# Ending a decoder layer on two 256-column banks instead of one of 512

## The diff under test

The last bank is now tile 1's left half, and it is kept as two accumulators of 256 columns, `d10a` in the bank where `d10` was and `d10b` in the bank that held the product `m7`. Each is filled, added and stored by itself. The order of the banks goes from `d00, d01, d10, d11` to `d00, d01, d11, d10a, d10b`, for both of the last two pairs.

```diff
-    order[1] = [..., "y0b", "m34", "d10"]
+    order[1] = [..., "y0b", "m34", "d10a"]
-    order[3] = [..., "y1b", "m7"]
+    order[3] = [..., "y1b", "m7", "d10b"]
...
+RESULTS = [("d00", 0, 0, BANK), ("d01", 0, BANK, BANK), ("d11", 1, BANK, BANK),
+           ("d10a", 1, 0, HALF_BANK), ("d10b", 1, HALF_BANK, HALF_BANK)]
...
-                for t in range(T):
-                    for n in range(2):
-                        sp.wait_ge(s.y_final, 2 * t + n + 1)
-                        cols_n = slice(n * BANK, (n + 1) * BANK)
-                        sp.dma_start(out[t][:, cols_n], m.y[:, t, cols_n]).then_inc(s.stored, 16)
-                sp.wait_ge(s.stored, 16 * 2 * T)
+                for k, (_, t, at, n) in enumerate(RESULTS):
+                    sp.wait_ge(s.y_final, k + 1)
+                    sp.dma_start(out[t][:, at:at + n], m.y[:, t, at:at + n]).then_inc(s.stored, 16)
+                sp.wait_ge(s.stored, 16 * len(RESULTS))
...
-                def down_bank(p, t, n):
+                def down_bank(p, name, t, start, n):
 
-                    i, use = down_piece(p), U[f"d{t}{n}"]
-                    first = 0 if n else BY_SEVEN
+                    i, use = down_piece(p), U[name]
+                    first = BY_SEVEN if start < BANK else 0
                     for c in range(2):
-                        at = slice(c * D + n * BANK, c * D + (n + 1) * BANK)
-                        done = three_passes(pe, use[:, :], m.hh[:, p % 2, c, own(t)], m.hl[:, p % 2, c, own(t)],
+                        at = slice(c * D + start, c * D + start + n)
+                        done = three_passes(pe, use[:, 0:n], m.hh[:, p % 2, c, own(t)], m.hl[:, p % 2, c, own(t)],
...
-                    for t in range(T):
-                        for n in range(2):
-                            done = down_bank(p, t, n)
+                    for name, t, at, n in RESULTS:
+                        done = down_bank(p, name, t, at, n)
...
-                for t in range(T):
-                    for n in range(2):
-                        use = U[f"d{t}{n}"]
-                        use.wait_full(dve)
-                        yn = m.y[:, t, n * BANK:(n + 1) * BANK]
-                        dve.tensor_tensor(yn, use[:, :], yn, ALU.add).then_inc(s.y_final, 1)
+                for name, t, at, n in RESULTS:
+                    use = U[name]
+                    use.wait_full(dve)
+                    yn = m.y[:, t, at:at + n]
+                    dve.tensor_tensor(yn, use[:, 0:n], yn, ALU.add).then_inc(s.y_final, 1)
```

More of the change, by code:

```diff
@@ L143, in bank_uses @@
     order[0] = ["x1a", "a0", "qT0"] + [f"p{j}" for j in range(0, 12, 2)] + ["y0a", "ry", "m12", "d00"]
-    order[1] = ["x1b", "q1", "qT1"] + [f"p{j}" for j in range(1, 12, 2)] + ["y0b", "m34", "d10"]
+    order[1] = ["x1b", "q1", "qT1"] + [f"p{j}" for j in range(1, 12, 2)] + ["y0b", "m34", "d10a"]
     order[2] = ["x2a", "m0a", "m1a", "kv0", "h1", "pv0", "pv1", "mpv0", "mpv1", "y1a", "m56"]
-    order[3] = ["x2b", "m0b", "m1b", "kv1", "c1", "stat_conv", "stat_attn0", "stat_attn1", "stat_mem0", "stat_mem1", "y1b", "m7"]
+    order[3] = ["x2b", "m0b", "m1b", "kv1", "c1", "stat_conv", "stat_attn0", "stat_attn1", "stat_mem0", "stat_mem1", "y1b", "m7", "d10b"]
     order[4] = ["x0a", "q2", "mqT"] + [f"s{j}" for j in range(0, 12, 2)] + ["attn10", "mem10", "G1", "d01"]
@@ L735, in down_by_seven @@
                         U["d01"].wait_free(pe)
-                    down_bank(p, 0, 1)
+                    down_bank(p, "d01", 0, BANK, BANK)
                     pe.wait_ge(s.hsl_ready, p + 1)
@@ L764, in down_by_seven @@
                         U["d11"].wait_free(pe)
-                    down_bank(p, 1, 1).then_inc(s.piece_used, 1)
+                    down_bank(p, "d11", 1, BANK, BANK).then_inc(s.piece_used, 1)
                 pe.wait_ge(s.ident_in, 16)
```

## The program it belongs to

```python
def swiglu_ffn(xn, w_gate, w_up, w_down):
    return (jax.nn.silu(xn @ w_gate) * (xn @ w_up)) @ w_down

def reference(...):
    for l in range(DEPTH):
        xn = rms_norm(x, norm_mix[l])
        ...
        x = x + swiglu_ffn(rms_norm(x, norm_ffn[l]), w_gate[l], w_up[l], w_down[l])
    return x
```

## The kernel as it stood

| what | value |
|---|---|
| time, median of 3 runs | 308.62 us |
| profiled execution's own span, slowest core | 308.9 us |
| spans of the 8 cores | 305.6 to 308.9 us |
| granted TensorE clock, all cores | 0.999 to 1.000 of full speed |
| TensorE matmuls busy | 297.0 us, 96% |
| VectorE busy | 235.3 us, 76% |
| ScalarE busy | 183.5 us, 59% |
| TensorE's share of the chain that ended last | 87% |

### Profiler output for the unedited kernel

One profiled execution on the slowest core, in us unless ns is written; L12 is line 12 of the kernel. 1 busy time (PEld: TensorE's weight loads), 2 busy tenths in 40 slices (PEclk: granted clock), 3 DMA queues, 4 the chain that ended last, 5 costly groups with the idle time before them and its releaser, 6 DMA issues.

```text
span 308.9 us, 5248 instructions; the slowest of 8 cores (305.6 to 308.9 us)
## 1 busy us (share of the span) xinstructions
PE 297.0 (96%) x2074; PEld 268.3 (87%) x2074; DVE 235.3 (76%) x342; ACT 183.5 (59%) x278; POOL 29.5 (10%) x75
## 2 busy tenths in 40 slices
PE   0999999999999999999999999999999999999995
PEld 0976887898876887999999999999999999999984
DVE  0667974988889388778979696969789796967943
ACT  1647989886899867659355554455462736455300
POOL 1000152005032030071000000000000000000000
PEclk9999999999999999999999999999999999999999
DMA  5999996176004343463565636464546374550003
GB/s 99 278 325 306 330 332 247 33 274 241 0 3 127 147 142 130 142 250 133 186 246 160 249 136 249 160 185 175 198 155 246 136 264 145 201 209 2 0 0 137
DMA packets 9384, 53.90 MB, mean 175 GB/s; under 512 B 1168, under 2 KB 1296, under 8 KB 3600
## 3 DMA queue, kind: packets, MB, share of 16 engines
q1 hardware_dynamic: 9360, 53.58, 50.5%
HBM read 52.52 MB, written 1.05 MB: 173 GB/s over the span
## 4 chain that ended last, share of the span: by engine, by line
PE 87%; DMA 5%; SPq 3%; ACT 2%; POOL 1%; issue 1%; DVE 0%; ACTq 0%; DVEq 0%
PE bank L159 26%; PE bank L161 26%; PE bank L160 26%; DMA weights_raw<-in_pieces 5%; PE bank L581 2%; PE bank L592 2%; SPq L394 2%; PE bank L606 1%; PE bank L436 1%; PE bank L469 1%; PE bank L473 1%; POOL rstd_km L169 1%; PE bank L471 1%; PE bank L619 1%; ACT probs L1010 1%
## 5 line engine op out<-in xcount | busy, mean ns | idle before, releaser
L900 ACT ACTIVATE weights_high<-weights_raw 128x2048 fp32r<-128x2048 f32 x44 | 84.0, 1916 | 61.0 <-PE bank L161 60.0
L1229 DVE TENSOR_TENSOR weights_low<-weights_raw,weights_high 128x2048 fp32r<-128x2048 f32 x44 | 101.1, 2298 | 10.2 <-ACT weights_high L900 10.2
L159 PE MATMUL bank<-y_high,weights_high 128*128 128x256 f32 x352 | 99.2, 282 | 0.0
L161 PE MATMUL bank<-y_high,weights_low 128*128 128x256 f32 x352 | 98.9, 281 | 0.0
L160 PE MATMUL bank<-y_low,weights_high 128*128 128x256 f32 x352 | 98.9, 281 | 0.0
L159 PEld LDWEIGHTS bank<-y_high,weights_high 128*128 128x128 f32 x352 | 66.3, 188 | 0.7 <-issue 0.3
L160 PEld LDWEIGHTS bank<-y_low,weights_high 128*128 128x128 f32 x352 | 66.3, 188 | 0.4
L161 PEld LDWEIGHTS bank<-y_high,weights_low 128*128 128x128 f32 x352 | 66.3, 188 | 0.0
L159 PE MATMUL bank<-weights_high,hid_high 128*128 128x512 f32 (+1 forms) x70 | 25.6, 366 | 0.0
L160 PE MATMUL bank<-weights_low,hid_high 128*128 128x512 f32 (+1 forms) x70 | 25.6, 366 | 0.0
L161 PE MATMUL bank<-weights_high,hid_low 128*128 128x512 f32 (+1 forms) x70 | 25.5, 365 | 0.0
(11 more groups left out here) (251 smaller groups left out, 565.0 us busy)
## 6 DMA issues: line engine op xcount, KB each, us to landing
weights_raw<-in_pieces SPq DMA_DIRECT2D x44, 1024.0 KB, 4.9
weights_raw<-in_pieces SPq DMA_DIRECT2D x8, 256.0 KB, 10.8
mask<-in_masks SPq DMA_DIRECT2D x1, 1536.0 KB, 18.0
mem_rows<-in_mem SPq DMA_DIRECT2D x2, 512.0 KB, 15.6
out<-x_then_y SPq DMA_DIRECT2D x4, 256.0 KB, 2.1
x_then_y<-in_x SPq DMA_DIRECT2D x2, 256.0 KB, 5.8
x_then_y<-in_x SPq DMA_DIRECT2D x1, 512.0 KB, 9.0
halo_rows<-in_x SPq DMA_DIRECT2D x1, 512.0 KB, 9.4
```

What stands on the lines that cost most here:

```text
L159: pe.matmul(out, sh, mh, start=start, stop=False)
L161: return pe.matmul(out, sl, mh, start=False, stop=stop)
L900: act.activation(weights(m.wh, i), m.raw[:, i % RAW_SLOTS, :], ACT.Copy).then_inc(s.high_ready, 1)
L1229: dve.tensor_tensor(weights(m.wl, i), m.raw[:, i % RAW_SLOTS, :], weights(m.wh, i), ALU.subtract).then_inc(s.low_ready, 1)
```

## Measured

The edit hardly moved the run time (+0.32%).

The changed kernel is slower by a third of a per cent: its time over that of the kernel before is 1.0032, with a 95% interval of 1.002 to 1.0044, about 1.0 us. The medians of all runs are 309.84 us (8 runs) and 308.63 us (8 runs). One run of each kernel, in which cores of one die ran at a lower clock, is left out of the ratio, and so are such runs of all kernels further on. Run again unaltered beside the kernel before, it came out the same: 1.003 (1.0014 to 1.0045). Where 0.5 us was to be gained, 1.0 us was lost.

A forecast was written before the change was run, and what follows sets the result against it. TensorE was taken to set the pace up to the last matmul, then a serial tail of about 3.2 us; 0.02 - 0.28 - 0.33 = -0.59 us took 308.62 to 308.03, said as 308.1 us for slower 1 KB rows, range 307.7 to 308.6.

The forecast's parts named there:

- the last store would run free: Tail after the last matmul: the store before moves 128 KB in 0.34 us, issued 0.7 us earlier, so the two shouldn't meet.
- The last store, -0.33 us: End of the tail: of 2.1 us for 256 KB, bytes flow some 0.67 us; half the bytes save 0.33 us.
- TensorE, +0.02 us: Tile 1's left half, last two pairs: 24 matmuls of 256 columns take 2.82 us against 2.80 for 12 of 512.
- The rival of the forecast: Same 24 matmuls, paced by stationary loads at 0.19 us each: +1.76 us, 309.8 us in all; no chance of its own.
- The last add, -0.28 us: VectorE after the last matmul: 256 columns from PSUM take 0.41 us against 0.69; the first half's add hides.

## Afterwards

### Why the prediction was wrong

The change makes the last bank two of 256 columns, each filled, added and stored by itself. Forecast were 308.1 us, with 307.7 to 308.6 as the range, from 308.62: plus 0.02 us on TensorE, minus 0.28 for the shorter last add, minus 0.33 for the last store of half the bytes. Measured was a ratio of 1.0032 (1.002 to 1.0044), 1.0 us slower.

**The main cause of the loss.** The change puts a fifth store behind the fourth, and a page of SyncE's own program code, one packet of 8,192 bytes that SyncE asks for behind its fourth store, now reaches one of the 16 DMA engines ahead of the last store. That engine's 8 rows of the store wait until the page is through. That was so on all sixteen cores of the two profiles of the change. The page's packet took 0.41 to 1.77 us there, and the store landed 2.3 to 3.2 us after its issue, where before it landed after 2.1 to 2.5. Moved forward by some 30 us, by 12 more instructions of SyncE ahead of the stores and with nothing else altered, the page took 0.31 us where no one waited for it, the last store landed after 1.9 to 2.3 us, and the changed kernel was faster than the kernel before: 0.9979 (0.9961 to 0.9997). With 8 instructions, side by side with the unaltered change, the mean core span went from 306.92 to 306.18 us, that is 0.74 us, where the kernel before had 306.51. The same 8 instructions in the kernel before gave 0.17 ± 0.08 us; if they do the same in the change whatever the page does, some 0.57 of the 0.74 us are the page's alone.

The Trainium skill says of this, on the page "Runtime: NRT & Kernel Launch", section "Instruction fetch mechanics", that the "sequencer drives its own DMA queue to fetch the next page while executing the current one", and that the cost of crossing a boundary of 16 KiB is mostly hidden. The first half fits the traces, where queue 8 brings pages of 16,384 bytes and queue 14 pages of 8,192 bytes while the engines work; the second doesn't hold for the last page of the changed kernel, whose shift was worth 0.74 us.

**The step that failed** is that the last store would run free, held up by no other transfer: "the store before it moves its 128 KB in 0.34 us and is issued 0.7 us earlier, so the two shouldn't meet". The two short stores indeed didn't meet: the rows of the first started up to 306.01 us, those of the second from 306.04 on. But only the stores were looked at. The kernel before had the page in plain view: in the DMA view of its last 13 us, the last slice that isn't empty shows 25 GB/s behind the last hump, which in a slice of 0.325 us is 8,100 bytes, the page, after the store had all its bytes out. It cost little there, since the fourth store was the last, and its packets stood ahead of the page. Without the page the store of the quickest core landed 2.62 us behind the last matmul's start, before the change 3.22 (in the mean of the eight cores 2.75 and 3.34). With 0.12 us for the later start that is 0.48 us gained, of 0.61 forecast for the add and the store together; the page took all of it back and more.

**The last store, -0.33 us: right as a mechanism, too large.** Its rows started over 0.48 us instead of 0.78 in the mean of the cores, once the page was out of the way, so the bytes saved 0.30 us. A row of 1,024 bytes took 46 ns, one of 2,048 bytes 86 (medians), so half the bytes took a little more than half the time. But the first row started 0.85 us after the issue instead of 0.80, and from issue to landing the quickest core gained 0.20 us, 1.86 for 2.06.

**TensorE, +0.02 us: right.** The 24 matmuls of 256 columns ran 0.116 to 0.117 us apart. The last starts 0.12 us later than the last of 512 did, and is as much shorter. The rival of the forecast, matmuls paced by the loads of their stationary operand at 0.19 us, did not come.

**The last add, -0.28 us: right in size, partly taken back.** It took 0.42 us for 0.69. But SyncE issued the store 0.087 us after it, and 0.027 us after it once the page was moved. Where the banks were two and the store one, of 256 KB, so that the page stayed behind it, the mean core span fell by 0.36 ± 0.09 us, which is this term within its error (the tail fell by 0.21).

**What was ruled out.** The order of the banks alone: +0.03 ± 0.08 us in the mean core span. TensorE's additional instructions, with one more page of their own: they were in the kernel with one store, which lost nothing (0.9988, 0.9968 to 1.0009). Two short stores in a row: they were in the changed kernel with the page moved too, which took 0.9979 of the time before.

**What stays open.** The slowest core's time lost 1.0 us in the first measurement and 0.9 in the second, the mean core span 0.42 us in the second. A further 0.11 us lies outside the span of the cores (below). The rest, some 0.4 us, has no cause shown. It may be the scatter of the slowest of eight cores, as the time of the kernel before alone ranged from 308.9 to 311.7 us on one chip. In the first measurement only one profile of each kernel can be compared, and there the change's tail is 0.14 us longer; how much of that 1.0 us is the page's was not measured. Nor did the slowest core's time by itself separate the change from the change with 8 instructions more, 1.0030 (1.0014 to 1.0045) and 1.0006 (0.9983 to 1.0029): what is shown of the page is shown by the mean core span and by the packets. That the page is asked for behind the fourth store is inferred from its moment, 1.4 to 2.5 us behind that store's issue in six kernels, and from its shift with SyncE's count of instructions; the request itself is in no row.

### What to carry to other kernels

At the end of a kernel look at all that the DMA engines move, the instruction queues included: one page of code ahead of the last store cost more here, 0.74 us, than the shorter add and the halved store gained together, 0.48 us. Its moment hangs on an engine's count of instructions, so an edit that adds a store or a wait can move it onto the critical path or off it; 8 or 12 idle instructions in a calm stretch put it where nothing waited for it. And where the slowest core is decided by the start, read the mean of the core spans and the tail by itself before you believe a difference of half a microsecond in either direction.

### What the runs showed that was not expected

- The same 8,192 bytes took 0.309 us on every core with the DMA engines nearly idle, 28 us ahead of the last matmul, and 0.41 to 1.77 us at the end of the changed kernel, when each core's stores were being written. Why it takes so much longer there was not tried.
- SyncE seems to be held as well while it asks for the page: with one bank added and stored in halves, the two adds ended 0.33 us apart and the issue of a store takes 0.33 us, but the two short stores went out 0.71 us apart, the second 0.41 us after its add had ended. That kernel was not run with the page moved.
- The time of a run is longer than the longest core span by a steady amount that the kernels don't share: 2.02 to 2.04 us for the kernel before, for the new order alone and for the kernel before with 8 instructions more; 2.12 to 2.14 us for the change and all its variants with a fifth add on VectorE; 2.21 us where VectorE waits for the stores. So 0.11 us of the measured loss lies outside the spans, in the change as well as in its faster variants. What it is, no row shows.
